# All latents of a hybrid decoder step accumulate in PSUM while x arrives, eight of nine tiles as three rounded products

## The chip, the cores and the metric

One Trainium2 chip, 8 cores on two dies (cores 0 to 3 and 4 to 7). Every core runs the same program on its own part of the tokens; nothing is exchanged. The metric is the device time of the slowest core, in microseconds, and less is better.

## The reference, cut to what matters

One decoder layer for a prompt of 1024 tokens (and 16 meta tokens) and for 8 running sequences of 8 new tokens with 4096 cached positions each. All in float32.

```python
xn = rms_norm(x, g_attn)
u_pool, q_lat, c_kv, k_r, gate_logits = split(xn @ w_in, [512, 384, 256, 32, 2048])
q = rms_norm(q_lat, g_q_lat) @ w_uq                  # 8 heads x 96
q = rms_norm(rope(q), head_gain)
c_kv, k_r = rms_norm(c_kv, g_kv_lat), rope(k_r)      # latents and rotary keys: outputs too
k = rms_norm(concat(c_kv @ w_uk, k_r), head_gain)    # 8 heads x 96
attn = softmax(q k^T) v                              # causal, and over the cached pages
pool = (trailing means over 2, 4, 8, 16 of u_pool - u_pool) @ w_pool_map * pool_scale
h = x + (sigmoid(g_pool) * pool + sigmoid(g_att) * attn) @ w_o
y = h + relu(rms_norm(h) @ w_ff1) ** 2 @ w_ff2
```

## The kernel before

Each core owns two blocks of 64 prompt tokens and one running sequence (136 columns, `TOK`), but makes the latents and keys of all prompt tokens itself. Its tokens lie in nine tiles: tile 0 the own 128, tile 1 the 8 new tokens and the 16 meta tokens (48 rows), tiles 2 to 8 the other 896. Tiles 0 and 1 have queries too. x arrives transposed, in eight slices `k` of 128 features (1104 columns each), with the slice of the latents' weights (256 latent, 32 rotary key, 384 query latent columns).

All engines run programs written out by hand, in order, and wait for one another on semaphores. The front, which the change rewrites, goes as follows.

- **Arrival.** Per slice ScalarE squares x (L866), GpSimd adds up the squares (L358), Vector scales x by the gain in place (L1151), and TensorE multiplies three tiles' latents (L406) and the query latents (L411). An f32 product is two instructions in the profile, for `latents` and everywhere in the front.
- **Steps** `g`. TensorE makes the latents of one of the other six tiles (8 products of 288 columns), turns a latent of an earlier tile (L436), makes keys (L449) and queries (L460), turns heads (L476), and in later steps fills in projections (`project`, L492: pooling channels and gates, 20 in all, two PSUM banks in turn). Vector and ScalarE do the statistics of each tile by themselves: mean, root, reciprocal, for x and for the latent, then the norm (L1058) and the rotary key; for the heads squares (L830), sums (L1122), root (L836), norm (L1133); the copies of turned heads go half to Vector (L1145), half to ScalarE (L856). Vector evicts the projections (L1164, L1172).
- **The weights' ring.** 95 tiles of 512 KB stream through 8 slots; tile i waits until tile i - 8 is used. The first is requested after the last latents.
- **The gather.** GpSimd issues nine indirect transfers for the cached pages (L379, L382) when all heads are turned, with the latents' buffers free.
- **Pooling.** Vector makes the windows (L1188) and differences (L1193); TensorE maps them (L504), Vector multiplies them into the gate (L1241).

Then the page stage (32 pages of cached latents as three rounded products each, L594 and L595), prompt attention, the merge, the output projection and the MLP (L757, L766) follow. An operand is rounded by ScalarE's copy into an `fp32r` tile, and the rest is a second `fp32r` tile that Vector makes by subtraction; high x high, high x low and low x high are added in PSUM.

Of the kernel before, what the change touches and what calls it, by code (L numbers as in the profile page):

```python
# [68 lines left out]
NT = len(TILES)  # L69

# [61 lines left out]
def program(nc, A, Y):  # L132
# [4 lines left out]
    wq = keep("wq", [P, 2, 2 * KV + HQ])  # L137
    kT, qT, kTn = keep("kT", [QK, H, KEYS]), keep("qT", [QK, H, TOK]), keep("kTn", [QK, H, NNEW])
    c_keys, c_sm, c_meta = keep("c_keys", [P, NK, KVR]), keep("c_sm", [SM, KVR]), keep("c_meta", [META, KV])
    gate_p, gate_a = keep("gate_p", [P, KD, TOK]), keep("gate_a", [P, KD, TOK])  # L140
    x_own = keep("x_own", [P, KD, TOK])
# [9 lines left out]
    gqk, gq, eps = keep("gqk", [QK, 1]), keep("gq", [QK, 2]), keep("eps", [P, 1])  # L151
    prob, qrz = keep("prob", [P, NPAGE + 1, HQ]), keep("qrz", [P, GT, HQ])
# [5 lines left out]
    front_w = Region(memory, keep.next)  # L158
    w_lat, w_uq = front_w("w_lat", [P, KD, LAT]), front_w("w_uq", [P, 3, H * QK])
    ring_at = Region(memory, keep.next)  # L160
    ring = ring_at("ring", [P, SLOTS, D])


    x_at = max(front_w.next, ring_at.next)
    x_r = Region(memory, x_at)
    xT = x_r("xT", [P, KD, XCOLS])
# [5 lines left out]
    b_r = Region(memory, s_r.next)  # L172
    mask = b_r("mask", [P, P * NK])
    a_r = Region(memory, x_at)
    pT, pT_meta = a_r("pT", [P, 2, NK, 2, P]), a_r("pT_meta", [META, 2, 2, P])


    f_at = max(x_r.next, b_r.next, a_r.next)
    f_r = Region(memory, f_at)
    x_sq, sq_sum = f_r("x_sq", [P, 2, XCOLS]), f_r("sq_sum", [P, XCOLS])  # L180
    lat, qlT = f_r("lat", [P, 2, KVR]), f_r("qlT", [P, NQ, OWN + SM])
    q_sq = x_sq[:, 1, 0:NQ * TOK]
    q_f = x_sq[:, 1, NQ * TOK:(NQ + 2) * TOK].rearrange("p (a n) -> p a n", a=2)
    qk, hsq = f_r("qk", [P, 2, 2, H, QK]), f_r("hsq", [P, 2 * H * QK])
    cT = f_r("cT", [P, 2, 2, P])
    g_ql, g_kv, rope = f_r("g_ql", [P, NQ]), f_r("g_kv", [P, KV]), f_r("rope", [P, NT, 2 * ROPE])
    krt, rt = f_r("krt", [P, 2, ROPE]), f_r("rt", [P, 2, H, ROPE])
    st = f_r("st", [P, NT, 80])
    c_r = Region(memory, f_at)
    c_past, kr_past = c_r("c_past", [P, NPAGE, KV]), c_r("kr_past", [P, NPAGE, ROPE])  # L190
    s_ss, s_var = c_r("s_ss", [P, NPAGE * H]), c_r("s_var", [P, NPAGE * H])
    s_sd, s_rinv = c_r("s_sd", [P, NPAGE * H]), c_r("s_rinv", [P, NPAGE * H])
    s_krss, s_lmax = c_r("s_krss", [P, NPAGE]), c_r("s_lmax", [P, HQ])
    s_top, s_den, s_rden = c_r("s_top", [HQ, 1]), c_r("s_den", [P, HQ]), c_r("s_rden", [HQ, 1])
    s_ctx = c_r("s_ctx", [HQ, KV])
    s_peak = c_r("s_peak", [P, HQ])
    ntop, den, rden = c_r("ntop", [P, H]), c_r("den", [P, H]), c_r("rden", [P, H])


    w_r = Region(memory, c_r.next)  # L200
    wqh, wql = w_r("wqh", [P, 2, 2 * KV + HQ], F32R), w_r("wql", [P, 2, 2 * KV + HQ], F32R)

    m_r = Region(memory, c_r.next)
    ctxT = m_r("ctxT", [P, 2, H, TOK])
# [6 lines left out]
    assert max(f_r.next, w_r.next, m_r.next, t_r.next) <= 212800, (f_r.next, w_r.next, m_r.next, t_r.next)  # L211
    assert t_r.next <= f_at
# [8 lines left out]
    names = ("qk_in", "cols_in", "tables_in", "xo_in", "wpm_in", "prefix_in", "mask_in", "kr_in", "stored", "y_stored",  # L221
# [3 lines left out]
             "sq", "sq_sum", "xg", "lat_p", "vx", "sx", "rx", "lat_c", "ss2", "v2", "s2", "r2", "c_n",  # L225
             "kr_m", "kr_r", "ct_p", "ct_c", "q_p", "q_a", "q_d", "qk_p", "k_c", "q_c", "k_r", "q_m", "q_r", "hsq", "ssh", "vh",
             "sh", "rh", "norm", "t_p", "td_c", "ta_c", "meta_c",

             "ssb", "vb", "sb", "rb", "proj", "u_c", "line", "win", "d", "raw", "sig", "pool_p", "gp",
# [17 lines left out]
    turns = [(i, which, half) for i in range(NT) for which in ((1, 0) if i < 2 else (1,)) for half in range(2)]  # L247
    turn_bank = lambda n: (7, 5, 2, 3)[n % 4]
    turns_of = lambda i: [n for n, t in enumerate(turns) if t[0] == i]

    copies = lambda n: 2 if turns[n][0] == 1 and turns[n][1] else 1
    by_dve = lambda n: turns[n][1] == 1 and turns[n][2] == 0

    def copied(n):

        return (S["td_c" if by_dve(n) else "ta_c"], sum(copies(m) for m in range(n + 1) if by_dve(m) == by_dve(n)))

    BEGUN = 3  # L260
    SOON = TILES[BEGUN - 1][0] + TILES[BEGUN - 1][1]

    parts = [(0, 0, SOON), (1, 0, XCOLS), (0, SOON, XCOLS)] + [(k, 0, XCOLS) for k in range(2, KD)]
    through = lambda k: 1 if k == 0 else k + 2
    STEPS = range(BEGUN, NT + 6)
    FREE_BANKS = (0, 1, 6, 7)
    lat_bank = lambda i: FREE_BANKS[i] if i < len(FREE_BANKS) else i % 2
    bank_before = lambda i: i - 4 if i < 6 else i - 2
    project_bank = lambda n: (n + 1) % 2

    latents_of = lambda g: (g, g + 1) if g == BEGUN + 1 else () if g == BEGUN + 2 or g >= NT else (g,)
    filled = {g: [0] if g == NT else [2 * (g - NT) - 1, 2 * (g - NT)] for g in STEPS if g >= NT}
    FILLED = 1 + max(n for v in filled.values() for n in v)


    mapped = {T_UKT - 5: (0, 1), T_UKT - 4: (2,), T_UKT - 3: (3,), T_UKT - 2: (4,), T_UKT - 1: (5, 6, 7)}
# [23 lines left out]

    with nc.Block() as block:

        @block.sync
        def _(sp):
            sp.dma_start(cols[:], A["cols"]).then_inc(S["cols_in"], 16)

            sp.dma_start(xT[:, 0, 0:SOON], A["xT"][:, 0, 0:SOON]).then_inc(front_in[0], 16)
            sp.dma_start(w_lat[:, 0, :], A["w_lat"][:, 0, :]).then_inc(S["cols_in"], 16)
            for k in range(1, KD):
                sp.dma_start(xT[:, k, :], A["xT"][:, k, :]).then_inc(front_in[k], 16)  # L310
                sp.dma_start(w_lat[:, k, :], A["w_lat"][:, k, :]).then_inc(front_in[k], 16)
                if k == 1:
                    sp.dma_start(xT[:, 0, SOON:XCOLS], A["xT"][:, 0, SOON:XCOLS]).then_inc(front_in[k], 16)
            sp.dma_start(w_uq[:], A["w_uq"]).then_inc(S["qk_in"], 16)
            for a, b, at in ((0, KV, 0), (KV, 2 * KV, KV + HQ)):
                sp.dma_start(wq[:, :, at:at + KV], A["w_uk"][:, :, a:b]).then_inc(S["qk_in"], 16)
            sp.dma_start(wpm[:], A["w_pool_map"]).then_inc(S["wpm_in"], 16)
            sp.dma_start(x_own[:], A["xT"][:, :, OWN_AT:OWN_AT + TOK]).then_inc(S["xo_in"], 16)
            for i in range(NSTREAM):
                if i == 0:  # L320

                    sp.wait_ge(S["lat_p"], NT)
                    sp.wait_ge(S["qk_p"], 2)
                elif i >= SLOTS:
                    sp.wait_ge(*used(i - SLOTS))
                sp.dma_start(slot(i), A["stream"][i]).then_inc(ring_in[i % SLOTS], 16)
                if i == T_UKT + 1:

                    sp.wait_ge(S["proj"], T_UKT)
                    sp.dma_start(mask[:], A["mask"]).then_inc(S["mask_in"], 16)  # L330
# [450 lines left out]
        def _(act):  # L781
# [86 lines left out]
            for g in range(1, NT + 7):  # L868
# [7 lines left out]
                if i < NT:  # L876
                    root_x(i)
# [654 lines left out]
```

## Time and profile before

| | |
|---|---|
| three timed runs | 434.36, 434.65, 436.43 us (median 434.65) |
| profiled execution, slowest core | span 432.0 us; no time of its own beside it |
| the other cores | 423.4 to 432.0 us |
| TensorE busy | 405.7 us (94%) |
| weight loads / Vector / ScalarE / GpSimd busy | 358.0 / 178.4 / 133.4 / 44.6 us |
| read from HBM | 65.6 MB, 154 GB/s over the span |

The page names a line of the kernel, the engine and the tiles (out<-in) of a group of instructions. PE is TensorE's matmul, PEld its weight load, DVE Vector, ACT ScalarE, POOL GpSimd, SP the engine that issues most transfers. A busy TensorE is not TensorE at its peak, as neighbouring matmuls overlap in the records. A wait is read from "idle before <- releaser". A row of the timeline merges like neighbours on one engine, and its end is its start and its duration together.

### The profile page before, as it was taken

The page shows a single profiled execution, that of the slowest core. Times are in us where ns is not written, and L with a number is a line of the kernel's source. Part 1 is how long each engine was busy: PE and PEld are TensorE (multiplying, and loading weights), DVE is VectorE, ACT ScalarE, POOL GpSimd, SP SyncE. Part 2 cuts the span into 40 slices and gives each one's busy share as a digit, 9 for nine tenths or more (in the row PEclk, how much of TensorE's full clock was granted, in tenths as well). Part 3 has the DMA queues.
Part 4 walks back from the last instruction along what each step waited for, and adds up shares of the span by engine and source line. Part 5 has one row for each costly group of instructions (what it writes and reads, how often), then busy time and mean ns, then how long its engine had stood idle before and what let it go on. Part 6 is the DMA issues. An engine that isn't in the chain of part 4 may idle for free.

```text
span 432.0 us, 7016 instructions; the slowest of 8 cores (423.4 to 432.0 us)
## 1 busy us (share of the span) xinstructions
PE 405.7 (94%) x2797; PEld 358.0 (83%) x2797; DVE 178.4 (41%) x458; ACT 133.4 (31%) x291; POOL 44.6 (10%) x50
## 2 busy tenths in 40 slices
PE   3799999899985999999999899999999999999997
PEld 1457748789984999999967677689999999999996
DVE  0354567676614436676775838024210000000001
ACT  1341434543340146455467456001210000000000
POOL 4594000000062100101000000000000000000000
PEclk9899999999996989999999999999999999999999
DMA  7994000295579593000000000006979999999961
GB/s 196 308 331 142 20 2 0 108 326 152 175 278 321 161 259 127 3 2 0 2 1 2 0 2 1 2 0 184 315 237 286 290 277 278 280 294 284 287 207 52
DMA packets 20511, 66.85 MB, mean 155 GB/s; under 512 B 2496, under 2 KB 4576, under 8 KB 20352
## 3 DMA queue, kind: packets, MB, share of 16 engines
q1 hardware_dynamic: 18720, 60.97, 45.9%
q0 software_dynamic: 1760, 5.45, 4.0%
q8 instruction: 22, 0.36, 0.4%
q14 instruction: 9, 0.07, 0.1%
HBM read 65.59 MB, written 0.82 MB: 154 GB/s over the span
## 4 chain that ended last, share of the span: by engine, by line
PE 73%; DVE 11%; DMA 4%; ACT 4%; SPq 2%; issue 2%; another core or an unknown queue 2%; DVEq 0%; ACTq 0%
PE ps L757 14%; PE ps L766 13%; PE ps L492 7%; PE ps L594 6%; PE ps L595 5%; DMA w_lat<-in_w_lat 4%; PE ps L665 4%; PE ps L739 3%; PE ps L676 3%; PE ps L406 3%; PE ps L449 2%; PE ps L517 2%; DVE st L1122 1%; ACT hsq L830 1%
## 5 line engine op out<-in xcount | busy, mean ns | idle before, releaser
L757 PE MATMUL ps<-hg,ring 128*128 128x136 f32 x512 | 64.4, 279 | 0.0
L766 PE MATMUL ps<-z,ring 128*128 128x136 f32 x512 | 64.2, 279 | 0.0
L757 PEld LDWEIGHTS ps<-hg,ring 128*128 128x128 f32 x512 | 61.6, 190 | 0.0
L766 PEld LDWEIGHTS ps<-z,ring 128*128 128x128 f32 x512 | 61.5, 190 | 0.0
L406 PE MATMUL ps<-w_lat,xT 128*128 128x288 f32 (+1 forms) x144 | 44.0, 445 | 11.2 <-DVE xT L1151 11.2
L1392 DVE SCALAR_TENSOR_TENSOR z<-ps,rstd_h 128x136 f32<-128x136 f32 x32 | 9.5, 300 | 100.3 <-PE ps L757 100.3
L492 PE MATMUL ps<-xT,ring 128*128 128x136 f32 (+1 forms) x320 | 42.5, 292 | 6.1 <-DVE gate_p L1164 5.7
L492 PEld LDWEIGHTS ps<-xT,ring 128*128 128x128 f32 x320 | 41.1, 197 | 6.5 <-issue 6.5
L406 PEld LDWEIGHTS ps<-w_lat,xT 128*128 128x128 f32 (+1 forms) x144 | 24.8, 190 | 25.7 <-issue 16.0
L1031 ACT ACTIVATE z<-z 128x136 f32<-128x136 f32 x32 | 10.0, 316 | 102.8 <-PE ps L766 101.4
L988 ACT ACTIVATE s_sq<-ps 128x512 f32<-128x512 f32 x32 | 19.0, 597 | 29.8 <-PE ps L595 25.9
L665 PE MATMUL ps<-pT,c_keys 128*128 128x256 f32 (+1 forms) x128 | 24.7, 346 | 0.4 <-DVE pT L1277 0.4
L665 PEld LDWEIGHTS ps<-pT,c_keys 128*128 128x128 f32 x128 | 21.2, 190 | 3.6 <-issue 1.5
L594 PE MATMUL ps<-wqh,s_ch 128*128 128x320 f32 x64 | 22.1, 345 | 0.2
L1300 DVE TENSOR_REDUCE s_ss<-s_sq 128x8 f32<-128x512 f32 x32 | 21.6, 676 | 0.0
L358 POOL TENSOR_TENSOR sq_sum<-sq_sum,x_sq 128x1104 f32<-128x1104 f32 x7 | 20.0, 2863 | 10.2 <-ACT sq_sum L866 9.4
L1151 DVE TENSOR_SCALAR xT<-xT,cols 128x1104 f32<-128x1104 f32 (+2 forms) x9 | 11.4, 1272 | 22.2 <-ACT x_sq L866 15.6
L594 PE MATMUL ps<-wqh,s_cl 128*128 128x320 f32 x64 | 20.2, 315 | 0.0
L594 PE MATMUL ps<-wql,s_ch 128*128 128x320 f32 x64 | 20.1, 313 | 0.0
L595 PE MATMUL ps<-wql,s_ch 128*128 128x256 f32 x64 | 18.4, 287 | 0.0
L595 PE MATMUL ps<-wqh,s_cl 128*128 128x256 f32 x64 | 18.2, 284 | 0.0
L595 PE MATMUL ps<-wqh,s_ch 128*128 128x256 f32 x64 | 18.2, 284 | 0.0
(209 smaller groups left out, 611.7 us busy)
## 6 DMA issues: line engine op xcount, KB each, us to landing
ring<-in_stream SPq DMA_DIRECT2D x95, 512.0 KB, 5.8
xT<-in_xT SPq DMA_DIRECT2D x7, 552.0 KB, 12.5
w_lat<-in_w_lat SPq DMA_DIRECT2D x8, 336.0 KB, 12.9
w_uq<-in_w_uq SPq DMA_DIRECT2D x1, 1152.0 KB, 17.2
x_own<-in_xT SPq DMA_DIRECT2D x1, 544.0 KB, 15.7
wq<-in_w_uk SPq DMA_DIRECT2D x2, 256.0 KB, 17.3
wpm<-in_w_pool_map SPq DMA_DIRECT2D x1, 512.0 KB, 17.1
mask<-in_mask SPq DMA_DIRECT2D x1, 512.0 KB, 6.3
```

What stands on the lines that cost most here:

```text
L358: nc.gpsimd.tensor_tensor(sq_sum[:], sq_sum[:], x_sq[:, k % 2, :], ALU.add).then_inc(S["sq_sum"], 1)
L406: nc.tensor.matmul(ps[0:r, lat_bank(i), 0:KVR], xT[:, k, at:at + r], w_lat[:, k, 0:KVR], start=k == 0, stop=k == KD - 1)
L492: last = nc.tensor.matmul(ps[:, project_bank(n), 0:hi - lo], slot(n)[:, k * P:(k + 1) * P], xT[:, k, lo:hi], start=k == 0, stop=k == KD - 1)
L594: nc.tensor.matmul(ps[:, bank, 0:KV + HQ], keys, w[:, rc, 0:KV + HQ], start=first, stop=end)
L595: last = nc.tensor.matmul(ps[:, bank + 1, 0:KV], keys, w[:, rc, KV + HQ:2 * KV + HQ], start=first, stop=end)
L665: nc.tensor.matmul(out[:, :, lo:P], c_keys[:, kt, rc * P:(rc + 1) * P], pT[:, pair % 2, kt, :, lo:P], start=kt == 0, stop=False)
L676: nc.tensor.matmul(ps[0:HQ, 0, 0:KV], prob[:, t, :], c_past[:, t, :], start=t == 0, stop=False)
L739: last = nc.tensor.matmul(ps[:, 5 + j % 2, 0:TOK], slot(T_O + j)[:, k * P:(k + 1) * P], merged[:, k, :], start=k == 0, stop=k == KD - 1)
L757: last = nc.tensor.matmul(ps[:, 3 + f % 3, 0:TOK], slot(w1_tile(f))[:, k * P:(k + 1) * P], hg[:, k, :], start=k == 0, stop=k == KD - 1)
L766: last = nc.tensor.matmul(ps[:, j // 3, (j % 3) * TOK:(j % 3 + 1) * TOK], slot(w2_tile(f))[:, j * P:(j + 1) * P], z2[:, f % 2, :], start=f ...
L988: nc.scalar.activation(s_sq[:, t % 2, :].rearrange("p (a n) -> p a n", a=2), ps[:, 3 + 2 * (t % 2):5 + 2 * (t % 2), 0:KV], ACT.Square).the ...
L1300: nc.vector.tensor_reduce(s_ss[:, H * t:H * (t + 1)], s_sq[:, t % 2, :].rearrange("p (h d) -> p h d", d=NOPE), AX.X, ALU.add).then_inc(S[" ...
```

## The change

- x arrives into four buffers (`x_raw`, slice k into k % 4) instead of eight; slices 4 to 7 wait for their buffer. Per slice ScalarE writes gain times x, rounded (`xh`), and the rounded weights (`wh`), then the squares; Vector writes `xg` (the own 168 columns, unrounded), the rest `xl` and `wl`. `xh` and `xl` have two buffers and wait for TensorE to be done with slice k - 2.
- TensorE accumulates all nine tiles' latents in seven banks while x arrives: tiles 1 to 8 as three products each per slice, the own tile and the query latents in f32 in the free columns of the banks. The square sums go in ahead of the last slice's products.
- Statistics of all tiles are batched: sums of squares by ScalarE or by Vector's `bn_stats`, one row of small operations for all nine; latents are evicted and normed in one operation each; rotary keys are rotated for all tiles at once.
- Steps `g` = 0 to 10 work in the order 5, 7, 0, 1, 2, 3, 4, 6, 8. Keys (but tile 1's) are six products of 512 columns. All 20 projections lie in and before these steps, and the pooled maps in steps 7 to 10, in the bank of the next projection, emptied by ScalarE.
- To ScalarE: all copies of turned heads, the queries' copies, pooled copies; sigmoids come in one long and one short part per gate, at the end. To GpSimd: the spreading of the rotary key over the heads, the pooling windows, one multiplication of all pooled gates.
- The gather is issued right after the latents, ahead of the rotary copies of tiles 2 and on. The requests for x_own (after the mask) and for the pooling map (in the ring's stream) move back; the ring's first four tiles come before the last latents are made.

The core of the diff (layout of memory, renamed semaphores and index changes left out):

```diff
+ORDER = (5, 7, 0, 1, 2, 3, 4, 6, 8)
+EVICTED = (5, 7, 0, 2, 3, 4, 1, 6, 8)
+XBUF = 4
+    FILL = (2, 2, 2, 2, 2, 2, 2, 1, 1, 1, 1)
+    filled = {g: list(range(2 + sum(FILL[:g]), 2 + sum(FILL[:g + 1]))) for g in range(len(FILL))}
+    mapped = {7: (0, 1), 8: (2, 3), 9: (4, 5), 10: (6, 7)}
+    evicted = lambda n: (S["u_c"], 5 * (n + 1)) if n < T_GATE else (S["raw"], n - T_GATE + 1)
...
 # GpSimd
+            spread_rope(0)
+            spread_rope(1)
             pool.wait_ge(S["index"], 1)
-            pool.wait_ge(S["t_p"], len(turns))
+            pool.wait_ge(S["lat_p"], NT - 1)
+            pool.wait_ge(S["ss"], 6)
...
+            for p in range(2, NT):
+                spread_rope(p)
+                if p - 2 < NGROUP:
+                    windows(p - 2)
...
+            nc.gpsimd.tensor_tensor(gate_p[:], gate_p[:], pooled_out[:], ALU.mult).then_inc(S["gp"], 1)
...
 # TensorE
+                for n, (x, w) in enumerate(((xh, wh), (xh, wl), (xl, wh))):
+                    last = nc.tensor.matmul(ps[:, bank, 0:KVR], x[:, k % 2, keys], w[:, k, :], ...)
...
+                        for n, (c, w) in enumerate(((cTh, wqh), (cTh, wql), (cTl, wqh))):
+                            last = nc.tensor.matmul(ps[:, 6, :].rearrange("p (a n) -> p a n", a=2), c[:, p % 2, rc, :], halves(w, rc), ...)
...
             for k in range(KD):
+                pe.wait_ge(*raw_in(k))
+                pe.wait_ge(S["xo"], k + 1)
                 query_latents(k)
+                own_latents(k)
+                pe.wait_ge(S["wh"], k + 1)
+                pe.wait_ge(S["wl"], k + 1)
+                if k == KD - 1:
+                    pe.wait_ge(S["sq_sum"], KD - 1)
+                    for i in range(NT):
+                        squares(i)
...
+                for i in range(1, NT):
+                    last = latents(i, k)
+            project(0)
+            query_squares()
+            for g in range(NT + 2):
+                fill = filled[g]
+                if g < NT:
+                    turn_latents(g)
+                if g == 0:
+                    project(1)
+                project(fill[0])
+                if 0 <= g - 1 < NT:
+                    keys_and_queries(g - 1)
+                if fill[1:]:
+                    project(fill[1])
+                for j in mapped.get(g, ()):
                     pooled(j)
+                if 0 <= g - 2 < NT:
+                    turn_heads(g - 2)
             s_turn(0)
...
 # in project(n)
+                    pe.wait_ge(*evicted(n - 2))
...
 # ScalarE
+            for g in range(NT + 2):
+                if g < NT:
+                    copy_turned(g)
+                if 0 <= g - 1 < NT:
+                    copy_keys(g - 1)
+                if g == NT + 1:
+                    nc.scalar.activation(gate_p[:, 0:KD - 1, :], gate_p[:, 0:KD - 1, :], ACT.Sigmoid).then_inc(S["sig"], 1)
+                    nc.scalar.activation(gate_a[:, 0:KD - 1, :], gate_a[:, 0:KD - 1, :], ACT.Sigmoid).then_inc(S["sig"], 1)
+                if 0 <= g - 1 < NT:
+                    square_heads(g - 1)
+                    root_heads(g - 1)
+                for j in mapped.get(g, ()):
+                    keep_pooled(j)
+                if 0 <= g - 2 < NT:
+                    copy_heads(g - 2)
...
 # Vector
+            mean_x()
+            nc.vector.reciprocal(rstd_b[:], stat_b[:, 1, :]).then_inc(S["found"], 1)
+            for i in range(4, 8):
+                moments(i)
+            mean_latents()
+            norm_lat(5)
+            query_means()
...
+            rotate_keys()
+            own_tables()
+            for g in range(NT + 2):
+                if g:
+                    for n in filled[g - 1]:
+                        take(n)
+                    if g < NT:
+                        low_turned(g)
+                if g == 1:
+                    norm_queries()
+                if 0 <= g - 1 < NT:
+                    rotate(g - 1)
+                    mean_heads(g - 1)
+                    norm_heads(g - 1)
+                if 0 <= g - 3 < NGROUP:
+                    deviations(g - 3)
```

`take(n)` is Vector's eviction of projection n (`channels` for the first four, `raw_gates` for the rest). `low_turned` subtracts the rounded turned latent from its PSUM bank. `rotate` now only rotates queries. `deviations` are the three subtractions of a pooling group that stood in `windows`.

## Rows read from the trace of the kernel before

**Rows 1.** The spans of two cores, one of each die, with TensorE's mean granted clock.
```profile
core 1: 432.0 us, clock 0.984
...
core 4: 423.6 us, clock 0.994
```

**Rows 2.** The chain that ended last: start us, us, what.
```profile
12.13 18.55 DMA w_lat<-in_w_lat
...
46.37 3.99 PE ps L406 x16
...
127.36 6.76 another core or an unknown queue
```

**Rows 3.** Stretches: busy and instructions of PE, PEld, DVE, ACT, POOL; clock, DMA, GB/s.
```profile
131.00:133.00 2.00, 0.00 (x0) 0.00 (x0) 0.00 (x0) 0.00 (x0) 1.95 (x3) 0.52 0.94 297
...
137.00:139.00 2.00, 2.00 (x15) 2.00 (x15) 0.91 (x6) 0.00 (x0) 0.00 (x0) 0.78 1.00 352
```

**Rows 4.** Timeline of the arrival of x: start us, us, engine, line, instruction.
```profile
13.13 1.12 ACT L866 ACTIVATE x_sq<-xT 128x1104 f32<-128x1104 f32 x1 [7.78 <-DMA xT<-in_xT]
...
15.07 6.04 POOL L358 TENSOR_TENSOR sq_sum<-sq_sum,x_sq 128x1104 f32<-128x1104 f32 x2 [9.36 <-ACT sq_sum L866]
...
17.91 0.80 DVE L1151 TENSOR_SCALAR xT<-xT,cols 128x1104 f32<-128x1104 f32 x1 [2.27 <-ACT x_sq L866]
...
20.32 1.37 DVE L1151 TENSOR_SCALAR xT<-xT,cols 128x1104 f32<-128x1104 f32 x1 [1.62 <-ACT x_sq L866]
...
26.61 0.86 PE L411 MATMUL ps<-xT,w_lat 128*128 128x136 f32 x6
...
36.24 0.77 PE L425 MATMUL ps<-ones,sq_sum 128*128 128x2 f32 x6
```

**Rows 5.** Durations of TensorE's groups, from the timeline and one stretch of the page stage.
```profile
52.48 4.03 PE L460 MATMUL ps<-w_uq,qlT 128*128 128x384 f32 x12
...
102.01 1.04 PE L476 MATMUL ps<-ident,qk 128*96 128x128 f32 x8
...
107.02 1.89 PE L449 MATMUL ps<-wq,cT 128*128 128x256 f32 x8
...
109.61 3.87 PE L492 MATMUL ps<-xT,ring 128*128 128x136 f32 x32
...
160.00:170.00 10.00, 10.00 (x80) 9.95 (x78) 7.82 (x16) 5.92 (x13) 0.00 (x0) 1.00 0.63 192
```

**Rows 6.** Timeline: from the keys of a tile to the next eviction.
```profile
85.97 0.59 ACT L818 ACTIVATE qk<-ps 128x512 f32<-128x512 f32 x1
...
89.56 0.84 ACT L830 ACTIVATE hsq<-qk 128x768 f32<-128x768 f32 x1
...
92.10 0.96 DVE L1133 TENSOR_TENSOR qk<-qk,st 128x768 f32<-128x768 f32 x1
...
111.82 0.28 DVE L1164 TENSOR_TENSOR gate_a<-ps,rstd_b 128x136 f32<-128x136 f32 x1
```

**Rows 7.** Timeline: the same for the own tile, with queries.
```profile
57.61 0.43 DVE L1113 TENSOR_TENSOR rt<-qk,rope 128x256 f32<-128x256 f32 x1
...
58.48 0.42 DVE L1117 TENSOR_TENSOR qk<-rt 128x256 f32<-128x256 f32 x1
...
59.41 1.47 ACT L830 ACTIVATE hsq<-qk 128x1536 f32<-128x1536 f32 x1
...
63.44 1.76 DVE L1133 TENSOR_TENSOR qk<-qk,st 128x1536 f32<-128x1536 f32 x1
```

**Rows 8.** Timeline: a reciprocal, and the way into the page stage.
```profile
40.96 1.19 DVE L1076 RECIPROCAL rstd_b<-stat_b 128x168 f32<-128x168 f32 x1
...
120.63 1.28 ACT L914 ACT_TABLE_LOAD   x1
...
150.46 0.47 ACT L919 ACTIVATE qz<-qT 64x32 f32<-64x32 f32 x2
...
154.50 0.38 PE L594 MATMUL ps<-wqh,s_ch 128*128 128x320 f32 x1
```

More of the change, by code:

```diff
@@ L200, in program @@
[L200 to L204, printed above, removed]
+    ctx_r = Region(memory, split_at)
+    ctxT = ctx_r("ctxT", [P, 2, H, TOK])
     t_r = Region(memory, x_at)
@@ L244, in streamed @@
         pe.wait_ge(ring_in[i % SLOTS], 16 * (i // SLOTS + 1))
-    turns = [(i, which, half) for i in range(NT) for which in ((1, 0) if i < 2 else (1,)) for half in range(2)]
+    turns = [(p, which, half) for p in range(NT) for which in ((1, 0) if ORDER[p] < 2 else (1,)) for half in range(2)]
     turn_bank = lambda n: (7, 5, 2, 3)[n % 4]
-    turns_of = lambda i: [n for n, t in enumerate(turns) if t[0] == i]
-    copies = lambda n: 2 if turns[n][0] == 1 and turns[n][1] else 1
-    by_dve = lambda n: turns[n][1] == 1 and turns[n][2] == 0
+    turns_of = lambda p: [n for n, t in enumerate(turns) if t[0] == p]
@@ L254, in copied @@
+    copies = lambda n: 2 if ORDER[turns[n][0]] == 1 and turns[n][1] else 1
     def copied(n):
[L256 to L267, printed above, removed]
@@ L268, in program @@
-    bank_before = lambda i: i - 4 if i < 6 else i - 2
-    project_bank = lambda n: (n + 1) % 2
[L271 to L276, printed above, removed]
+        return (S["ta_c"], sum(copies(m) for m in range(n + 1)))
@@ new lines, in program @@
+    AT_OWN, AT_NEW = ORDER.index(0), ORDER.index(1)
+    SOON = TILES[2][0] + TILES[2][1]
+    parts = [(0, 0, SOON), (0, SOON, XCOLS)] + [(k, 0, XCOLS) for k in range(1, KD)]
+    through = lambda k: k + 2
+    part_in = lambda k, a: (S["late_in"], 16) if a else (front_in[k], 32 if k else 16)
+    raw_in = lambda k: (front_in[k], 32) if k else (S["cols_in"], 32)
+    found = {name: n + 1 for n, name in enumerate(("vx", "vb", "rx", "iv", "rb", "mm", "mv", "ss_bn", "ss0", "vt", "v2", "m", "tot"))}
@@ L279, in program @@
+    pooled_bank = lambda j: 1 - project_bank(filled[next(g for g in mapped if j in mapped[g])][0])
+    latent_of = lambda i: EVICTED.index(i) + 1
+    evicted = lambda n: (S["u_c"], 5 * (n + 1)) if n < T_GATE else (S["raw"], n - T_GATE + 1)
     score_at = lambda hd: 0 if hd < 2 else 1536 * ((hd + 1) % 2)
@@ L404, in latents @@
             def latents(i, k):
-                at, r = TILES[i]
-                nc.tensor.matmul(ps[0:r, lat_bank(i), 0:KVR], xT[:, k, at:at + r], w_lat[:, k, 0:KVR], start=k == 0, stop=k == KD - 1)
+                at, bank = TILES[i][0], lat_bank(i)
+                keys = slice(at - SM_AT, at - SM_AT + P)
+                for n, (x, w) in enumerate(((xh, wh), (xh, wl), (xl, wh))):
+                    last = nc.tensor.matmul(ps[:, bank, 0:KVR], x[:, k % 2, keys], w[:, k, :], start=k == 0 and n == 0 and bank in (0, 1, 4),
+                                            stop=k == KD - 1 and n == 2, skip_group_check=True)
@@ L1228, in _ @@
[L1228 to L1242 removed]
+            dve.wait_ge(S["cols_in"], 16)
@@ L1245, in s_copy @@
+            for n in filled[NT + 1]:
+                take(n)
             def s_copy(g):
```

803 lines of the change are left out of this document (434 added, 369 removed).

## The prediction

> **What bounds the kernel now.** I read the spans of the cores first. The profiled execution lasts 432.0 us on the slowest core, and a core of the other die needs 8.4 us less for the same program [rows 1]. No separate time of this execution is listed; the three timed runs lie 2.4 to 4.4 us above its span, and I add 2.65 to the span to get their median.
>
> Then the chain that ended last. Its last 130 us are the MLP, in which TensorE never waits, and the change leaves that alone. In the front the chain runs through the arrival of x (to about 31 us), then through the latents of the tiles left over, 4.0 us each [rows 2], then through heads and projections. At 127 to 134 us it runs through something outside the core: the weight tile for a projection lands late while GpSimd's page gather shares the transfers. This stretch is most of what tells the dies apart. TensorE rests from 128.9 to 134.6, and its granted clock falls to half (1.2 of 2.4 GHz) from about 132 to 138 [rows 3]. Outside this, TensorE is nearly always busy from 37 to 150 us. So the question is how much work leaves TensorE there, and whether what remains is fed in time.
>
> **Arrival of x: longer.** Before, three tiles and the query latents run per slice of x; six tiles (24 us) remain when x is in. Now all nine run per slice. Per slice TensorE does 24 products of 288 columns. The page stage makes the same kind of product, with 256 and 320 columns by turns, at 80 in 10.00 us, 0.125 us each [rows 5]: 3.0 us. The query latents take 0.86 as before [rows 4], the own tile's two f32 pieces about 0.60 (288 columns against the 408 of the queries). Sum 4.45 us, against slices that come 2.9 us apart. So the stage changes from bound by transfers to bound by TensorE. The second slice can't start its products before about 16.2 (its data is complete at 13.1, then ScalarE's copy 1.1 [rows 4], Vector's difference 1.3 and that of the weights), and with 3.0 of products it ends at 19.3. Six more end at 46.0. The sums of squares move ahead of the last slice's products: three cost 0.77 [rows 4], so nine cost 2.3, and the broadcast sum 0.5: 48.8.
>
> Vector and GpSimd collide here. Vector's scaling of a slice takes 0.80 between two of GpSimd's additions, but begun at 20.32 it takes 1.37 and ends 0.6 after the addition does (15.07 + 6.04 = 21.11) [rows 4]: it stood until the addition was over. Now Vector has two-input operations there (difference of x 1.3, of the weights 0.36) and a scaling of 0.2; with GpSimd's 2.83 the four make 4.7 per slice if they exclude each other, 0.25 more than TensorE's 4.45. Over seven slices that is 0 to 2 us, and the squares wait for the last addition. I take 1.0: the latents end at 49.8. The Trainium skill ("SBUF — State Buffer", Who interferes with whom) says that a Vector instruction with two SBUF inputs is excluded by a GpSimd one that reads SBUF, and the other way round. By that rule the cost is the upper bound, 2 us; the row shows it for the scaling only.
>
> **Statistics: short, but in series.** After the last latents come a projection (2.3), ScalarE's last squares behind Vector's reciprocal of 168 columns (1.19 [rows 8]) and four moments (0.4 each), then the square sums of the queries (0.9), the first eviction 0.5 and the query means 0.6. The first turn starts at 55.1. Then Vector evicts nine tiles, takes two projections, rotates all rope keys (nine operations, 2.1) and makes the index: to 62.0. Taking projection 2 makes it 62.6, and projection 4 starts at 62.7; TensorE has waited 1.2.
>
> **The steps: where the gain is lost.** In step g TensorE turns a latent (0.25), projects (1.86 [rows 5]), makes the keys of tile g-1, projects again, and turns the heads of tile g-2 (1.04 with its tail [rows 5]). The keys as six products of 512 columns cost 1.3 by the page stage's rate, against 1.89 as f32 [rows 5]. Work per step: 6.3 us. But the first projection of a step needs the bank that Vector frees at the start of its own iteration, and in Vector's queue this take stands behind the norm of tile g-2. From the end of those keys: ScalarE starts after 0.04, copy to square 0.64, square to end of norm 3.50 (89.56 to 93.06), take 0.21, back to TensorE 0.05 [rows 6]: 4.44. So a step lasts 1.86 + 1.30 + 4.44 = 7.6, not 6.3. Before, a tile's latents (4.0) covered just this wait.
>
> Tile 0 and tile 1 carry queries too. Their chain is copies 1.5, rotation 1.3 (57.61 to 58.90), square to norm 5.79 (59.41 to 65.20) [rows 7], the deviations 0.35 and 0.26 as above: 9.2. The first projections of the steps then start at:
> step 2: 62.7 + 3.16 + 4.44 = 70.2; step 3: 77.8; step 4: keys and queries (1.3 + 3.9, by L460's 4.03 [rows 5]) end at 84.9, plus 9.2: 94.1; step 5: 94.1 + 1.86 + 5.75 (all in f32) = 101.7, plus 9.2: 110.9; steps 6 and 7, with 0.35 for deviations: 118.8 and 126.8.
> From step 8 the next projection waits for ScalarE to empty the pooled bank, behind the square and root of a tile: 3.5 after the keys. That gives 133.5, 140.1 and 146.8. TensorE waits 6.2 us ahead of step 4 and 5.3 ahead of step 5, about 25 us in all from 55 on.
>
> After step 10 ScalarE has heads to copy (1.1), a table load (1.28 [rows 8]), two long sigmoids (0.95 each), two pooled copies (0.5), the last heads (1.1) and two short sigmoids (0.5): its copy into qz starts at 153.1. Before it started at 150.46, and 4.04 later came the first page product [rows 8]. From there the kernels are alike. That is +2.65.
>
> **The clock.** A rest of 5.7 us cost half speed until 3.8 us after it, so 1.9 us [rows 3]. Two such rests lie on the path now. The first (6.2) is priced at 1.9; the second (5.3, shorter than the one seen) lies between 0 and 1.9, and I take 1.0. Bounds: 0 and 3.8.
>
> **What hides, and its cover.** The gather (nine issues, 4.7 MB) moves ahead to about 62. Eight weight tiles are in by then and the steps ask for 0.5 MB each 3.8 us, half of what they asked where they starved, so no wait; without this cover the 5.7 us come back. GpSimd's queue: behind the nine issues (11 us) stand the rope copies and windows; tile 2's is needed at 80, done by 77. The multiplication of gates by GpSimd (2.8) ends before the square of the ropes is wanted by the first page group. SP holds mask, x_own and the tiles after 21 for it, none wanted before 280. wql, the weights and x_own's move cost nothing on the path: SP loads w_uq by 31, its first user runs at 80.
>
> Sum: 2.65 + 1.9 + 1.0 = 5.5. Span 437.5, time 440. So removed 24 us of latents, 5 us of keys and the gather's stall; added 12.7 us of arrival and 25 us of waits.
>
> **Rivals.**
> A, forecast: Vector's queue order gates the steps, and the time is 437 to 444. Chance 0.43. For it: every link has a row. Against: links were seen behind other work, not alone.
> B, same waits, but the clock stays full in both rests: +2.65, 437.3; with no collision at arrival +1.65, 436.3. Within 0.5% (below 436.8) it needs that and the clock: chance 0.2.
> C, faster: the chains from keys to take are shorter than their rows add up to, as neighbours on one queue overlap by 0.1. They enter as 4 x 4.44 + 2 x 9.2 + 3 x 3.5 = 46.7 us. To end below 432.5 they must be 7.6 us, 16%, shorter; at 25% it is 428.5. Chance 0.17.
> D, collisions in every step: nine rope copies and ten window additions of GpSimd (0.5 each) stand in Vector's way, 5 us if half of them do so twice, and arrival takes its other 1.0; with the second clock price 1 us more: 445 to 448. The trace shows no GpSimd work beside Vector in this stretch. It is what the rule cited above from the Trainium skill ("SBUF — State Buffer", Who interferes with whom) would do at its worst. Chance 0.2.
>
> What a measurement of this kernel can tell from no change is about 0.5%, 2.2 us. Faster: C, and 0.02 that I take off A for links I have not seen: 0.19. Same: B, 0.2. Slower: 0.61. The range reaches from 430 (most of C) to 448 (D); A's own range is 437 to 444.
>
> **What would show it.** Arrival: the last latents end near 50, slices 4.4 apart. Steps: keys to next first projection 4.4, steps 7.6 apart; two rests of 5 to 6 us after the tiles with queries, clock at half behind them. No wait on the ring near 62 to 80. First page product near 157 to 160. Dies within 1 us of each other. It is wrong if the takes come early, if the steps are near 6.3, or if arrival ends well away from 50.

## The result, and the profile after

The changed kernel takes 457.3 us (454.9 to 460.6) against 435.5 us (434.4 to 437.2) of the kernel before: ratio 1.051, 95% interval 1.045 to 1.058. It is 22 us slower. The forecast was 440, so 4.5 us more than before, and 457.3 is outside its range of 430 to 448. In the rest of this text a kernel's time is the median of those of its runs in which neither die was slowed, since in some runs one die is slower whatever the kernel.

The spans of the profiled execution (460.6 us), with TensorE's mean granted clock, against [rows 1]:

```profile
core 1: 458.8 us, clock 0.919
core 2: 448.5 us, clock 0.966
core 3: 450.9 us, clock 0.966
...
core 5: 455.4 us, clock 0.958
```

Cores 0 and 1 show a granted clock of 0.80 in the mean from 56 to 100 us, and the other six 0.87 to 0.94, so I read cores 2, 3 and 5. Before, the mean clock of a span was 0.984 and 0.994; now it is 0.966 on cores 2 and 3. That is the first sign of where the time is.

From step 2 on, core 3's TensorE rests ahead of the first projection of every step. The timeline, filtered to the line of the projections, for steps 2 to 6 and 8 (start us, us; in brackets the rest before it, and who ended it):

```profile
75.10 2.09 PE L588 MATMUL ps<-xg,ring 128*128 128x136 f32 x16 [2.46 <-DVE gate_p L1302]
...
83.40 3.14 PE L588 MATMUL ps<-xg,ring 128*128 128x136 f32 x16 [1.84 <-DVE gate_p L1302]
101.76 3.55 PE L588 MATMUL ps<-xg,ring 128*128 128x136 f32 x16 [6.44 <-DVE gate_p L1302]
120.36 3.97 PE L588 MATMUL ps<-xg,ring 128*128 128x136 f32 x16 [5.31 <-DVE gate_p L1302]
131.06 3.03 PE L588 MATMUL ps<-xg,ring 128*128 128x136 f32 x16 [1.77 <-DVE gate_p L1302]
...
149.74 2.09 PE L588 MATMUL ps<-xg,ring 128*128 128x136 f32 x16 [2.06 <-ACT pooled_out L950]
```

The rests are those of the forecast: 6.4 and 5.3 us ahead of steps 4 and 5 (forecast 6.2 and 5.3). But the projections of steps 3 to 6 take 3.0 to 4.0 us, also those behind rests of 1.8 us, and a projection at full clock takes 2.0 to 2.1. Not every rest does this: behind the 2.46 us ahead of step 2 and the 2.06, 2.28 and 2.32 us ahead of steps 8 to 10 the projection takes 2.09. The clock by stretches, core 3 (PE busy and instructions, granted clock, transfers' share, GB/s):

```profile
76.00:92.00 16.00, 14.15 (x77) 0.89 1.00 332
92.00:108.00 16.00, 9.56 (x56) 0.79 0.31 114
108.00:124.00 16.00, 10.69 (x61) 0.83 0.10 35
124.00:140.00 16.00, 13.33 (x90) 0.85 0.19 66
```

In the kernel before the same core showed 1.00 in each of these stretches but for the last (0.79), where it had its one long rest, of 5.34 us.

The chain that answers to [rows 6], after the keys of the first tile (from core 3's timeline of all engines, from the last keys' product to the next projection):

```profile
70.17 0.39 PE L535 MATMUL ps<-wqh,cTl 128*128 128x512 f32 x1
...
70.61 0.60 ACT L902 ACTIVATE qk<-ps 128x512 f32<-128x512 f32 x1 [3.70 <-PE ps L535]
...
71.23 0.84 ACT L919 ACTIVATE hsq<-qk 128x768 f32<-128x768 f32 x1
...
73.78 0.96 DVE L1287 TENSOR_TENSOR qk<-qk,st 128x768 f32<-128x768 f32 x1
...
74.66 0.29 DVE L1302 TENSOR_TENSOR gate_p<-ps,rstd_b 128x136 f32<-128x136 f32 x1
```

From 70.41, when TensorE leaves the keys, to 75.10, when the next projection starts, 4.69 us pass; 4.44 was forecast. The take (L1302) stands behind the norm (L1287), as said.

The arrival, core 3, answering to [rows 4]: Vector's scaled copy of x's own columns takes 0.30 us alone and 2.61 beside a GpSimd addition, the difference of the weights 0.45 and 2.79, the difference of x 1.19 and 3.50 (from the timelines of GpSimd and of Vector):

```profile
22.97 6.32 POOL L390 TENSOR_TENSOR sq_sum<-sq_sum,x_sq 128x1104 f32<-128x1104 f32 x2 [1.31 <-ACT x_sq L967]
...
29.68 2.56 POOL L390 TENSOR_TENSOR sq_sum<-sq_sum,x_sq 128x1104 f32<-128x1104 f32 x1 [0.39 <-ACT x_sq L967]
```

```profile
23.17 2.61 DVE L1331 TENSOR_SCALAR xg<-x_raw,cols 128x168 f32<-128x168 f32 x1
...
26.81 2.79 DVE L1341 TENSOR_TENSOR wl<-w_raw,wh 128x288 fp32r<-128x288 f32 x1
...
29.74 3.50 DVE L1337 SCALAR_TENSOR_TENSOR xl<-x_raw,cols,xh 128x944 fp32r<-128x944 f32 x1
```

The last product of the latents starts at 48.9 to 54.3 us over the eight cores, mean 51.6. Core 2's starts at 49.4, and its projection 4 at 62.6, where 49.8 and 62.7 were forecast; core 2 is not late until then. From there to the copy into qz it is: 62.6 to 167.9, forecast 62.7 to 153.1, so 15 us of its excess lie in the steps.

### The profile page after: what moved, and what is told of

The parts are those of the page before. It is cut to its first block, busy times and chain, and to the rows that moved or that the text cites. A ratio compares the mean times of both kernels' runs of the same rounds, so it can differ in the third digit from the quotient of the medians.

```text
span 458.8 us, 7112 instructions; the slowest of 8 cores (448.5 to 458.8 us)
## 1 busy us (share of the span) xinstructions
PE 418.5 (91%) x2861; PEld 382.4 (83%) x2861; DVE 181.4 (40%) x395; ACT 144.6 (32%) x295; POOL 56.4 (12%) x72
## 4 chain that ended last, share of the span: by engine, by line
PE 73%; DVE 11%; ACT 8%; issue 4%; DMA 3%; SPq 0%; DVEq 0%; ACTq 0%
PE ps L859 13%; PE ps L868 13%; PE ps L696 6%; PE ps L588 6%; PE ps L697 5%; PE ps L472 4%; PE ps L767 4%; PE ps L841 3%; PE ps L778 3%; PE ps L535 3%; DMA w_raw<-in_w_lat 3%; DVE st L1275 2%; PE ps L549 2%; ACT hsq L919 2%; PE ps L613 2%
## 5 line engine op out<-in xcount | busy, mean ns | idle before, releaser
L588 PE MATMUL ps<-xg,ring 128*128 128x136 f32 (+1 forms) x320 | 54.9, 340 | 22.3 <-DVE gate_p L1302 16.4
L588 PEld LDWEIGHTS ps<-xg,ring 128*128 128x128 f32 x320 | 52.1, 238 | 26.1 <-issue 25.7
L1275 DVE TENSOR_REDUCE st<-hsq 128x8 f32<-128x768 f32 (+2 forms) x9 | 10.2, 1129 | 40.8 <-ACT hsq L919 40.8
L472 PE MATMUL ps<-wh,xh 128*128 128x288 f32 x64 | 21.1, 330 | 3.2 <-issue 1.8
L696 PE MATMUL ps<-wqh,s_ch 128*128 128x320 f32 x64 | 23.7, 370 | 0.0
L902 ACT ACTIVATE qk<-ps 128x512 f32<-128x512 f32 (+1 forms) x9 | 5.4, 597 | 56.3 <-PE ps L535 34.8
L696 PE MATMUL ps<-wql,s_ch 128*128 128x320 f32 x64 | 21.1, 329 | 0.0
L390 POOL TENSOR_TENSOR sq_sum<-sq_sum,x_sq 128x1104 f32<-128x1104 f32 x7 | 18.3, 2614 | 21.8 <-ACT x_sq L967 21.6
L472 PE MATMUL ps<-wl,xh 128*128 128x288 f32 x64 | 20.0, 312 | 0.0
L472 PE MATMUL ps<-wh,xl 128*128 128x288 f32 x64 | 19.8, 310 | 0.0
## 6 DMA issues: line engine op xcount, KB each, us to landing
wpm<-in_w_pool_map SPq DMA_DIRECT2D x1, 512.0 KB, 10.1
```

What stands on the lines that cost most here:

```text
L390: nc.gpsimd.tensor_tensor(sq_sum[:], sq_sum[:], x_sq[:, k % 2, :], ALU.add).then_inc(S["sq_sum"], 1)
L472: last = nc.tensor.matmul(ps[:, bank, 0:KVR], x[:, k % 2, keys], w[:, k, :], start=k == 0 and n == 0 and bank in (0, 1, 4), stop=k == KD - ...
L588: last = nc.tensor.matmul(ps[:, project_bank(n), SIDE:SIDE + hi - lo], slot(n)[:, k * P:(k + 1) * P], xg[:, k, lo:hi], start=k == 0, stop= ...
L696: nc.tensor.matmul(ps[:, bank, 0:KV + HQ], keys, w[:, rc, 0:KV + HQ], start=first, stop=end)
L1275: nc.vector.tensor_reduce(st[0:r, p, 0, a:2 * H], hsq[0:r, a * QK:2 * H * QK].rearrange("p (h d) -> p h d", d=QK), AX.X, ALU.add).then_inc ...
```

## The experiments

The changed kernel itself was not run again beside these experiments; each is set against its 457.3 us, and where a ratio to the kernel before is given, that kernel ran beside it.

**Every rest filled.** The rests stay, and TensorE works in them.

```diff
+                if g >= 2:
+                    pe.wait_ge(S["k_c"], g - 1)
+                    for _ in range({1: 2, 2: 8, 3: 7, 4: 24, 5: 20, 6: 7, 7: 7, 8: 8, 9: 8, 10: 8}[g]):
+                        nc.tensor.matmul(ps[:, 6, 0:P], ones[:], xg[:, 0, 0:P], start=True, stop=True, skip_group_check=True)
                 project(fill[0])
```

> The rests stay where they are, but TensorE works through most of each: before the first projection of steps 2 to 10 it makes 8, 7, 24, 20, 7, 7, 8, 8 and 8 extra f32 products of 128 columns (about 0.21 us each at full clock), into the keys' bank, which is read no more then. They write nothing that is used. If the short rests cost their excess through the clock: the first projections take 2.1 us again in place of 2.8 to 4.0, and the time falls by 9 to 12 us, to 445 to 448. If the clock hides behind the rests, which are set by Vector's queue in any case (a slow projection only delays what waits anyway), or if collisions set the steps: 0 to -3 us, 454 to 457. If the extra products come late and push the projections: up to +3.

Measured: 447.2 us (446.6 to 447.5), ratio 1.024 (1.015 to 1.033) to the kernel before, 10.1 us less than the changed kernel. Core 3 in the last three of the stretches shown above:

```profile
92.00:108.00 16.00, 14.91 (x100) 1.00 0.30 116
108.00:124.00 16.00, 15.16 (x135) 1.00 0.28 93
124.00:140.00 16.00, 15.21 (x118) 1.00 0.05 11
```

Useless work makes the kernel 10 us faster: it holds the clock. The clock cost 10.1 us, and 2.9 were forecast. The intervals of the two ratios to the kernel before, 1.051 and 1.024, do not meet.

**The short rests alone, the long ones alone.** The same edit, once without steps 4 and 5 and once with these alone.

> As the run with busy rests, but the two long rests, ahead of steps 4 and 5, stay empty; only the seven short ones (1.8 to 2.5 us) are filled. If the clock is paid for the long rests alone, as forecast: 457.3 stays within 1 us here. If the short rests cost most of it: 448 to 452, so 5 to 9 us less.

> The counterpart: only the two long rests (6.4 and 5.3 us) are filled, the short ones stay empty. If the clock is paid for the long rests alone, as forecast (2.9 us): 453 to 455, and the projections behind the short rests are at full speed. If the short rests cost most of it: 452 to 456 with clocks at half still behind them, and this run and its counterpart add up to the 10 us of filling all.

Measured: short rests filled 452.6 us (one run), long rests filled 449.9 (two runs, 449.2 and 450.6). So 4.7 and 7.4 us less than 457.3; together 12.1, where filling all gave 10.1. The first, on core 3:

```profile
92.00:108.00 16.00, 10.20 (x42) 0.79 0.22 78
108.00:124.00 16.00, 10.70 (x66) 0.79 0.19 66
124.00:140.00 16.00, 15.42 (x128) 1.00 0.14 38
```

and the second:

```profile
92.00:108.00 16.00, 14.92 (x100) 1.00 0.14 49
108.00:124.00 16.00, 13.39 (x117) 1.00 0.31 99
124.00:140.00 16.00, 12.01 (x78) 0.90 0.03 4
```

In these stretches the clock falls behind rests that stayed empty and not behind filled ones. The two long rests, priced at 1.9 and 1.0, cost 7.4; the seven short ones, priced at nothing, 4.7. With one and two runs, and no ratio to the kernel before, these shares are less sure than the 10.1. The short rests' 452.6 is just above the 448 to 452 expected, and the long rests' 449.9 is below both ranges given for it, so their price was again taken too low.

**The take early.** Vector takes the first projection of a step ahead of the tile's rotation, mean and norm.

```diff
                 if g:
-                    for n in filled[g - 1]:
+                    for n in filled[g - 1] if g == 1 else filled[g - 1][1:] if g <= NT else ():
                         take(n)
...
                 if 0 <= g - 1 < NT:
+                    take(filled[g][0])
                     rotate(g - 1)
```

> Vector takes the first projection of a step before it rotates, averages and norms the tile, in the same step, where the changed kernel takes it at the start of the next step, behind the norm. Nothing else changes. If Vector's queue order makes TensorE's rests (25 us on core 3 of the changed kernel) and with them the half clock (30.6 us of records at half, worth about 11 us): nearly all rests go and the clock is back to about 0.99, so 457.3 falls by 25 to 33 us, to 424 to 432. If the rests come from the chain through the heads whatever the order (TensorE then waits at the turn of the heads in place of the projection): 0 to -8 us. If the excess over the forecast is the clock alone and the rests stay: 0.

Measured: 435.4 us (431.8 to 436.1), ratio 0.998 (0.994 to 1.002) to the kernel before. 22 us come back from moving one eviction in one queue. Core 3:

```profile
92.00:108.00 16.00, 13.95 (x96) 0.89 0.36 121
108.00:124.00 16.00, 13.94 (x95) 0.90 0.11 34
```

```profile
68.75 2.02 PE L588 MATMUL ps<-xg,ring 128*128 128x136 f32 x16
...
75.06 2.12 PE L588 MATMUL ps<-xg,ring 128*128 128x136 f32 x16
...
85.22 2.02 PE L588 MATMUL ps<-xg,ring 128*128 128x136 f32 x16
```

These are the first projections of steps 2 to 4, with no rest ahead of them, against 75.1, 83.4 and 101.8. The queue order made these rests; those ahead of steps 8 to 10 remain (2.1 to 2.3 us), and one of 2.05 us appears ahead of the second projection of step 5. The time is 3 us above the range that I expected. The spans point to where that is:

```profile
die 0 (median of its cores): 424.5 us, clock 0.984
die 1 (median of its cores): 428.7 us, clock 0.982
```

Core 3 is at 423.2, core 5 at 432.1.

**Pooled copies before the root too.**

```diff
                     square_heads(g - 1)
+                    for j in mapped.get(g, ()):
+                        act.wait_ge(S["pool_p"], mapped[g][-1] + 1)
+                        keep_pooled(j)
                     root_heads(g - 1)
...
-                for j in mapped.get(g, ()):
+                for j in mapped.get(g, ()) if g > NT else ():
```

> The early take, and besides ScalarE copies the pooled columns of steps 7 to 9 before the root of a tile and not after it. If the steps from 8 on are held by the pooled bank (rests of 2.1 to 2.3 us before them on core 3, ended by ScalarE's pooled copies), this takes another 2 to 5 us off the early take alone, to 420 to 430. If the early take frees these steps already, or the pooled copies wait for TensorE then: within 1 us of the early take alone.

Measured: 431.3 us (two runs, 430.6 and 432.1), 4.1 less than the early take alone. The rests ahead of steps 8 to 10 shrink from 2.1 to 2.3 us to 0.6 to 0.9, which is 4.3 us in sum; about 0.9 comes back ahead of the first turn of the page stage (1.25 became 2.19). The two times lie at the lower end of the nine of the early take (431.8 to 436.1), so the size rests more on the trace than on them.

**The gather spread.** GpSimd issues it in four parts, behind rope copies 3 to 6.

```diff
-            pool.indirect_dma_start(kr_past...
-            for g in range(NG):
-                pool.indirect_dma_start(c_past[:, GT * g:GT * (g + 1), :]...
             for p in range(2, NT):
                 spread_rope(p)
+                if p == 3:
+                    pool.indirect_dma_start(kr_past...
+                for g in range(2 * (p - 3), 2 * (p - 2)) if 3 <= p < 3 + NG // 2 else ():
+                    pool.indirect_dma_start(c_past[:, GT * g:GT * (g + 1), :]...
```

In the changed kernel alone:

> The changed kernel with the gather spread in the same way, and nothing else. If the gather delays the steps of the changed kernel too (core 5 waited 2.45 us for a weight tile at 73.7 us and 0.6 twice after it; the median is that of the slowest core): -2 to -5 us, 452 to 455. If it is hidden, as forecast, since the queue order gives the tiles time: within 1 us of 457.3.

Measured: 453.0 us (452.3 to 453.0), 4.3 less. Core 5 of the changed kernel, and then of this one:

```profile
76.00:84.00 8.00, 4.72 (x32) 0.89 0.99 303
84.00:92.00 8.00, 6.28 (x27) 0.68 0.98 335
```

```profile
76.00:84.00 8.00, 6.45 (x44) 0.91 0.39 133
84.00:92.00 8.00, 8.00 (x44) 1.00 0.21 66
```

With the gather at once the transfers are full from 76 to 92 and the step that starts at 73.7 lasts 12.0 us there (9.9 on core 2); spread, it lasts 9.6. What held it is not late weight tiles. Core 5 with the gather at once:

```profile
80.20 0.31 PE L568 MATMUL ps<-ident,qk 128*96 128x128 f32 x1 [0.60 <-issue]
...
81.23 0.60 ACT L902 ACTIVATE qk<-ps 128x512 f32<-128x512 f32 x1 [8.84 <-remote]
```

TensorE pauses within the turning of heads, which needs no tile, and within a projection whose first 15 products have run. ScalarE's copy of the keys starts 4.1 us after the last of their products, where on core 3 it starts at once, and the profile names no engine or transfer of the core that it waited for ("remote"). Cores 4 to 7 all have such a wait in step 2, of 7.5 to 8.8 us in all, where cores 2 and 3 wait 6.4 and 4.8 for TensorE; with the gather spread none has. So the gather issued at once holds these engines, and by what way is open. The 2.45 us at 73.7 that the expectation puts down to a tile are the rest of the queue order: core 3 has 2.46 us there, and core 5 still 2.46 with the gather spread. With both early moves:

> The early take and the early pooled copies, and besides GpSimd issues the page gather in four parts, behind the rope copies of steps 5 to 8 (queue order 3 to 6), and not all nine at once ahead of them. With both early moves core 5 waited for weight tiles from 74 to 79 us and its clock was 0.79 to 0.89 from 76 to 92 while the transfers were full, and the cores of its die ended 5 to 8 us behind the other's. If the gather takes those transfers: these waits go, the dies end within 2 us, and 433.3 falls by 4 to 7, to 426 to 429. If the tiles are late without it (the transfers of the x stage are only made up then): no change. If GpSimd's issues now stand before rope copies that the steps wait for: 0 to +4.

Measured: 427.8 us (426.4 to 428.1), 3.5 below the 431.3 of the version before it, but without a ratio to the kernel before; so once more:

> The kernel with the early take, the early pooled copies and the spread gather once more, for a ratio to the kernel before on an undisturbed chip. Its three undisturbed times so far are 426.4, 427.8 and 428.1. If the gather cost the slowest cores 4 to 5 us: 427 to 429, a ratio near 0.982 to the kernel before. If those were good times by chance: 431 to 434, as with the gather at once.

Measured: 428.2 us (426.9 to 428.9), ratio 0.979 (0.974 to 0.984). The dies:

```profile
die 0 (median of its cores): 423.6 us, clock 0.977
die 1 (median of its cores): 424.1 us, clock 0.975
```

This version does all that the change does and beats both kernels. I call it the best version below.

**Rests filled and the gather spread.** Queue order as in the changed kernel.

> The changed kernel with every rest filled (as in the run with busy rests) and the gather spread, the queue order left as it is. If clock (10.1) and gather (4.7) are separate costs: 457.3 less 14.8, so 441 to 444, and what is left over the forecast of 440 is the step chain (about 0.3 us more per step than summed) and the arrival. If the two share a cause (cores that wait for tiles also lose their clock): 444 to 447.

Measured: 443.6 us (443.4 to 445.4), ratio 1.015 (1.008 to 1.022). That is 13.7 less than the changed kernel: 10.1 for the clock and 3.6 for the gather behind it, against 4.3 alone, so nearly separate costs. The intervals of this ratio and of the one with the rests filled alone (1.024) overlap, so the gather's 3.6 is less sure than the 13.7.

**Short additions.** GpSimd's additions of the squares cut to 8 columns. This leaves out most of the sums of squares, so the results are not the reference's.

```diff
-                nc.gpsimd.tensor_tensor(sq_sum[:], sq_sum[:], x_sq[:, k % 2, :], ALU.add)
+                nc.gpsimd.tensor_tensor(sq_sum[:, 0:8], sq_sum[:, 0:8], x_sq[:, k % 2, 0:8], ALU.add)
```

> GpSimd's additions of the squares of x take 8 columns in place of all, so Vector has the arrival stage to itself. This leaves out most of the sums of squares, and the statistics are not the reference's. If the collision of Vector and GpSimd costs the arrival about 3 us: Vector's differences take 1.2 and 0.45 us in place of 3.5 and 2.8, the slices are 4.4 us apart without waits, the latents end 2 to 4 us earlier, and the time falls by 2 to 4 us, to 453 to 455. If the last slice is held by something else (the squares of the queries, the clock): within 1 us of no change.

Measured: 454.4 us (453.2 to 456.8), 2.9 less, with a range that overlaps that of the changed kernel. Vector is then never held in the arrival; each full difference of x takes 1.20:

```profile
28.77 1.20 DVE L1337 SCALAR_TENSOR_TENSOR xl<-x_raw,cols,xh 128x944 fp32r<-128x944 f32 x1 [2.56 <-ACT xh L960]
```

The last latents' product starts at 49.2 in the mean of the cores, against 51.6. As x comes at different times on different cores, the firmer number is the way from Vector's difference of the second slice to the last product: 36.2 us in the mean of the cores with the additions, 33.6 without, so 2.6. In the best version:

> The best kernel so far with GpSimd's additions of the squares cut to 8 columns, which leaves out most of the sums of squares (statistics not the reference's). If the collision of Vector and GpSimd in the arrival costs 2 to 3 us whatever comes after it: 424.5 to 426.5. If the arrival of x itself sets the end of the latents on the slowest cores: within 1 us of the best kernel.

Measured: 423.5 us (422.5 to 427.8), ratio 0.972 (0.965 to 0.979), 4.7 less than with the additions; the latents' mean is 49.1 against 51.4, and the way from the second slice 33.4 against 36.0. That is more than I expected; the intervals of the two ratios overlap, and the traces of the arrival show 2.6 us of it.

**Two last rests filled.** In the best version, 6 products ahead of the second projection of step 5 and 9 ahead of the page stage's first turn.

```diff
+                if g == 5:
+                    pe.wait_ge(S["k_c"], g)
+                    for _ in range(6):
+                        nc.tensor.matmul(ps[:, 6, 0:P], ones[:], xg[:, 0, 0:P], start=True, stop=True, skip_group_check=True)
...
+            for _ in range(9):
+                nc.tensor.matmul(ps[:, 6, 0:P], ones[:], xg[:, 0, 0:P], start=True, stop=True, skip_group_check=True)
             s_turn(0)
```

> The best kernel with its two rests of 2.0 and 2.2 us filled: 6 extra f32 products of 128 columns ahead of the second projection of step 5, 9 ahead of the first turn of the page stage. In its profile the clock was 0.50 from 106 to 110 and from 142 to 146 on core 3, behind these two. If a rest of 2 us is what drops the clock: both stretches are back at 1.00 and 428.3 falls by 3 to 6, to 422 to 425. If the clock falls there for another reason (the many turns of heads behind them): within 1 us of 428.3.

Measured: 426.2 us (425.0 to 427.4), ratio 0.981 (0.978 to 0.984), beside 0.979 without: no gain that these runs can tell, and outside both ranges of the expectation. The entry to the page stage, on core 3, without the products and then with them:

```profile
138.00:142.00 4.00, 3.35 (x17) 0.63 0.09 34
142.00:146.00 4.00, 4.00 (x31) 0.50 0.50 132
```

```profile
138.00:142.00 4.00, 4.00 (x36) 1.00 0.41 135
142.00:146.00 4.00, 3.27 (x34) 1.00 0.01 2
```

There the filling did what was expected: from the products with qz to the first scores 62.8 us became 59.4. At step 5 it did harm. Its wait for ScalarE's copy of the keys, which stands behind copies of heads, made the rest longer, 2.77 us where it was 2.04:

```profile
107.35 2.93 PE L661 MATMUL ps<-xg,ones 128*128 128x128 f32 x12 [2.77 <-ACT qk L909]
```

and on core 0 the way from step 5 to the products with qz grew from 40.8 to 42.9 us. Gain and loss all but cancel.

## Why the prediction was wrong, step by step

**The sign and the mechanism of the waits** were right. Forecast A says that Vector's queue order gates the steps; the early take shows it, with 22 us. The rests stand ahead of the steps that were named, and the two long ones are within 0.3 us of their forecast lengths. The size was off by 17.3 us (457.3 against 440.0), in these terms:

**The price of the clock: the step that failed most.** The sum held 2.9 us, with 3.8 as its upper bound: "A rest of 5.7 us cost half speed until 3.8 us after it, so 1.9 us", for two rests. It was 10.1. The short rests were priced at nothing because no row of before had one: on core 3, between 37 us and the stall at 128.7, TensorE never rested for more than 1.3 us. So their price was unknown, and should have been bounded from both sides like the others: by the row at hand, 1.9 us for each of nine rests, up to 17 us. What a rest cost was not one price either: 3.14 us in place of 2.09 behind one of 1.84, and nothing at once behind one of 2.46. Rival B argued about the clock in the wrong direction only, that it might stay full.

**The gather hidden: failed.** "Eight weight tiles are in by then ... so no wait" was an account of tiles in store and mean rates. On core 5 the transfers were full from 76 to 92 us, and engines stood still there at places where they awaited no tile. Price 3.6 us behind the clock's, 4.3 alone. The forecast's own reading of before had the answer: the stall there is what told the dies apart, and it moved with the gather. Once the queue order is mended the die medians are 424.5 and 428.7, and with the gather spread as well 423.6 and 424.1. But it took that stall for a late weight tile, and no row says so. TensorE waited for Vector's eviction, whose projection had ended at 128.9:

```profile
134.15 0.30 DVE L1164 TENSOR_TENSOR gate_p<-ps,rstd_b 128x136 f32<-128x136 f32 x1 [6.79 <-remote]
```

An account of tiles in store could not cover such a stall.

**The chain of a step: right in kind, short in size.** With the clock full (all rests filled), core 2's first projections of steps 1 and 8 start at 62.7 and 136.8, so 74.1 apart; forecast 133.5 - 62.7 = 70.8. Term by term: the keys take 1.48 and not 1.3 (six products at 0.23 to 0.24 us and not 0.217), the chain 4.69 and not 4.44. In step 3 there is a collision besides: one norm takes 1.25 us in place of 0.96 beside a GpSimd addition. From step 8's start to the products with qz it is 20.6 against 19.6. Together 4.3 us.

**The arrival: mis-sized.** Held operations cost 2.9 us by the times with shortened additions and 2.6 by the traces, where 1.0 was taken and 2 was the bound. The bound added busy times, 4.7 us of Vector and GpSimd per slice; the trace shows the order matters too: Vector stands at a short copy of 0.30 us for 2.6, and the difference that TensorE wants stands behind it. Clean, the last product starts at 49.2, and the sum without collision has the latents end at 48.8. The Trainium skill ("SBUF — State Buffer", Who interferes with whom) says that a Vector operation in a 2-port mode and GpSimd exclude each other for the whole instruction, and so do one with two SBUF inputs and a GpSimd instruction that reads SBUF. For two inputs the rows agree: 2.79 us in place of 0.45 for the difference of the weights. The scaled copy, with one input, takes 2.61 in place of 0.30, as it would in such a mode; no row shows its mode.

Sum of the misses: clock 7.2, gather 3.6, chain 4.3, arrival 1.9: 17.0 of the 17.3 us. The chain's term is from core 2, the others from medians of the slowest core on different chips, so an agreement this close is partly luck. A check on the two smaller terms: with rests filled and gather spread the forecast would be 437.1, without its clock term, and chain and arrival make that 443.3, where 443.6 was measured.

**The rivals.** B and C are out: the clock fell, and the chain of a step was 6% longer (4.69 against 4.44), where C needed 16% shorter. D, collisions in every step, is out for the steps, while its part in the arrival came true and more: GpSimd's operations beside the chain are short (0.4 to 0.6 us each), and of the nine norms of core 3 only that of step 3 is longer, by 0.29 us. D's range was nearest to the time, mostly for a wrong reason. The first page product was forecast at 157 to 160 and came at 173.7 on core 3; the dies were to end within 1 us of each other, and cores 2 and 5 are 6.9 apart.

## What to carry to other kernels

When a change takes work from the engine that is the bound, count the rests it leaves and price each as clock as well as time, with bounds from nothing to the dearest row at hand: here useless products in the rests gave back 10 of 22 us, and moving one eviction ahead of a norm gave back all. Before the freed engine is fed, look for the instruction that frees its next bank, and what stands ahead of it in its queue. A transfer is hidden only if the rows of its new place show room there at the moment it runs, not in the mean.

## What the runs showed of the hardware

- Behind rests of TensorE as short as 1.8 us, in work that is otherwise dense, its granted clock fell to half (1.2 of 2.4 GHz). After the rest of 1.84 us the projection took 3.14 us and not 2.09; filling a rest of 2.2 us with products took the clock behind it from 0.50 to 1.00.
- The length of the rest alone does not decide it. On cores 2 to 7 of the changed kernel the projection of step 3, behind rests of 1.84 us and more, is slowed on all six; those of steps 8 and 10, behind 2.06 and 2.31 us, on none. With the long rests filled, core 3 shows this in steps 7 and 8:

```profile
132.68 2.09 PE L588 MATMUL ps<-xg,ring 128*128 128x136 f32 x16 [1.93 <-DVE gate_p L1306]
...
139.78 2.82 PE L588 MATMUL ps<-xg,ring 128*128 128x136 f32 x16 [2.06 <-ACT pooled_out L954]
```

  What decides it was not isolated.
- The clock also fell with no rest just before. In the last slice core 3 of the changed kernel makes the sums of squares, products of 2 columns (2.14 us of them, at 47.37), and the latents' products behind them run at half:

```profile
50.00:52.00 2.00, 2.00 (x11) 0.53 1.04 383
52.00:54.00 2.00, 2.00 (x12) 0.61 1.00 359
```

  Three of the eight cores (0, 3 and 5) show it behind these products. The narrow products alone do not explain it: over the eleven kernels that make the additions it is 28 of 88 cores, and none of 16 in the two with short additions, which run the same products in 2.07 us. The cause stays open.
